# A fused encoder layer: sample groups between prompt groups in attention, transposes among the pooling products, shared rotary turning, dots from slab 4

### What does this kernel compute?

```python
def encoder_layer(x, ...):
    h = rms_norm(x, norm1_g)
    z = h @ w_in                      # -> pool (512) | q (8x64) | k (2x64) | v (2x64)
    mix = concat([pool_mixer(zp, pool_w, pool_scale),
                  gqa_attention(zq, zk, zv, q_norm_g, k_norm_g)])
    x = x + mix @ w_out
    return x + peer_ffn(rms_norm(x, norm2_g), peer_wq, peer_subkeys, peer_u, peer_v)

def pool_mixer(...):                  # 4 groups of 128 channels, windows 2, 4, 8, 16
    mean = (csg[:, hi] - csg[:, lo]) / (hi - lo)
    outs.append((mean - xf[..., sl]) @ pool_w[gi])

def gqa_attention(...):
    q = apply_axial_rope(rms_norm(q, q_norm_g), ang_r, ang_c) * ATTN_SCALE
    k = apply_axial_rope(rms_norm(k, k_norm_g), ang_r, ang_c)
    s = einsum('bqkgd,bskd->bkgqs', qblk, k)
    o = einsum('bkgqs,bskd->bqkgd', softmax(s), v)

def peer_ffn(...):                    # 8 heads, top 16 of 128 x 128 experts
    hid = einsum('cd,chkd->chk', xc, u[e])
    a = gelu(hid) * g
    out = einsum('chk,chkd->cd', a, v[e])
```

### Which lines change?

- The six groups of a pass go prompt, sample, prompt, prompt, prompt, sample; two of the evictions move with them.
- GpSimd turns the even tiles and VectorE the odd ones, with a scratch of its own.
- The five transposes of k and q are issued among the pooling products. Their evictions write the high part of q straight into its place in the features and VectorE makes the low part, so the copy and the split at the start of each pass are gone.
- The last pooling group's products are done within the first pass, in other PSUM banks.
- An exponential of one word is computed ahead of the transposes; the four passes are written out on TensorE where a loop ran three of them.
- The dots of VectorE begin in slab 4 with 5/3 in a slab, where 8/5 in a slab began in slab 0; one set of gate loads is issued two slabs earlier.

```diff
--- before.py
+++ after.py
...
-    return 8 * min(e + 1, 82) // 5 + 13 * max(e - 81, 0) // 5
+    return 5 * max(min(e - 3, 78), 0) // 3 + 13 * max(e - 81, 0) // 5
...
         qkr = view(A_, 13824, TT, QK)
-        qT_all = view(A_, 0, 4, TOK)
-        qTh, qTl = FTh[:, 3, :], FTl[:, 3, :]
         PTh, PTl = (view(w, 0, 2, 4, 2 * P) for w in (Wh_, Wl_))
         qpT = view(A_, 6144, 2, 2, TOK)
         xs = view(A_, 6144, TT, D)
         skT = view(A_, 15360, 16, P)
         xst = view(A_, 6144, KD, TOK)
-        pooled = view(B_, 0, 2, TOK)
+        pooled = [B_[:, 0:TOK], B_[:, TOK:2 * TOK], B_[:, 0:TOK], A_[:, 1024:1024 + TOK]]
         zn = view(B_, 1536, 2, QK)
         rt = view(B_, 2816, 2, 320)
+        rt_dve = view(A_, 0, 2, 320)
         gqk = B_[:, 3456:4096]
...
-        units = [(q, hh, t + i) for q, (t0, n) in enumerate(SEQ_TILES) for t in range(0, n, 2)
-                 for hh in range(2) for i in range(2)]
+        groups = [(0, 0, 0), (1, 0, 0), (0, 0, 1), (0, 2, 0), (0, 2, 1), (1, 0, 1)]
+        units = [(q, hh, t + i) for q, t, hh in groups for i in range(2)]
+        last_group = [max(g for g, x in enumerate(groups) if x[0] == q) for q in range(2)]
+        def rope_views(t, scratch):
+
+            src = zn[:, t % 2, :].rearrange("p (g a i) -> p g a i", a=2, i=16)
+            dst = qkr[:, t, :].rearrange("p (g a i) -> p g a i", a=2, i=16)
+            c = cos[:, t, :, :].unsqueeze(1).to_broadcast([P, 10, 2, 16])
+            s = sin[:, t, :, :].unsqueeze(1).to_broadcast([P, 10, 2, 16])
+            ta, tb = (scratch[:, i, :].rearrange("p (h g i) -> p h g i", g=2, i=16) for i in range(2))
+            lo, hi = (src[:, :, a, :].rearrange("p (h g) i -> p h g i", g=2) for a in range(2))
+            dlo, dhi = (dst[:, :, a, :].rearrange("p (h g) i -> p h g i", g=2) for a in range(2))
+            return ta, tb, ((lo, c, hi, s, ALU.subtract, dlo), (lo, s, hi, c, ALU.add, dhi))
+
         NG = len(units) // 2
...
                     load_v(e - v_first)
-                if e == v_first + 9:
+                if e == v_first + 7:
                     sp.wait_ge(g_out[1], 16 * 4 * (NBLK // 2))
...
                         act.wait_ge(mix_mm, 2 * (gi - 2) + q + 1)
-                    nc.scalar.activation(pooled[:, gi % 2, t0 * P:(t0 + n) * P], ps[:, q, 0:n * P],
+                    nc.scalar.activation(pooled[gi][:, t0 * P:(t0 + n) * P], ps[:, q + (6 if gi == 3 else 0), 0:n * P],
                                          ACT.Copy).then_inc(pool_ev, 1)
             def mix_out(gi):
                 for q, (t0, n) in enumerate(SEQ_TILES):
                     act.wait_ge(mix_mm, 2 * gi + q + 1)
-                    nc.scalar.activation(FTh[:, 4 + gi, t0 * P:(t0 + n) * P], ps[:, 2 + q, 0:n * P], ACT.Copy,
-                                         scale=pool_scale[:, gi:gi + 1]).then_inc(mix_hi, 1)
-
-            pooled_out(0)
-            for gi in range(1, 4):
-                pooled_out(gi)
-                mix_out(gi - 1)
-
+                    nc.scalar.activation(FTh[:, 4 + gi, t0 * P:(t0 + n) * P], ps[:, q + (6 if gi == 3 else 2), 0:n * P],
+                                         ACT.Copy, scale=pool_scale[:, gi:gi + 1]).then_inc(mix_hi, 1)
+
+            def flip_out(r):
+                act.wait_ge(qk_tr, r + 1)
+                dst, b, ok = (kTh, 6, k_hi) if r == 0 else (FTh[:, r - 1, :], 6 - 2 * (r % 2), q_hi)
+                nc.scalar.activation(dst[:, 0:512], ps[:, b, :], ACT.Copy).then_inc(ok, 1)
+                nc.scalar.activation(dst[:, 512:768], ps[:, b + 1, 0:256], ACT.Copy).then_inc(ok, 1)
+
+            nc.scalar.activation(exp_word, vecs[:, 0:1], ACT.Exp)
             act.wait_ge(zero_v, 2)
             nc.scalar.activation(Vh2, z[:, :, V_COL:V_COL + P].rearrange("p t (a b) -> p t a b", a=2),
                                  ACT.Copy).then_inc(v_parts, 1)
-            def take_pair(j):
-                nc.scalar.activation(qTh, qT_all[:, ds(j, 1), :].squeeze(1), ACT.Copy).then_inc(q_hi, 1)
-
-            for r in range(5):
-                if r == 1:
-                    mix_out(3)
-                act.wait_ge(qk_tr, r + 1)
-                dst, b, ok = (kTh, 4, k_hi) if r == 0 else (qT_all[:, r - 1, :], 4 + 2 * (r % 2), q_ev)
-                nc.scalar.activation(dst[:, 0:512], ps[:, b, :], ACT.Copy).then_inc(ok, 1)
-                nc.scalar.activation(dst[:, 512:768], ps[:, b + 1, 0:256], ACT.Copy).then_inc(ok, 1)
-                if r == 1:
-                    act.wait_ge(q_ev, 2)
-                    take_pair(0)
+            flip_out(0)
+            pooled_out(0)
+            flip_out(1)
+            pooled_out(1)
+            mix_out(0)
+            flip_out(2)
+            pooled_out(2)
+            mix_out(1)
+            flip_out(3)
+            mix_out(2)
+            flip_out(4)
...
                 t0, n = SEQ_TILES[q]
-                act.wait_ge(pv_mm, j * NG + (2 * q + 6))
+                act.wait_ge(pv_mm, j * NG + (last_group[q] + 3))
                 nc.scalar.activation(FTh[:, ds(j, 1), t0 * P:(t0 + n) * P].squeeze(1), ps[:, 6 + q, 0:n * P],
                                      ACT.Copy).then_inc(o_hi, 1)
             def pair(j, first=False):
-                if not first:
-                    act.wait_ge(qk_mm, j * NU)
-                    take_pair(j)
                 for u, (q, hh, t) in enumerate(units):
                     n = SEQ_TILES[q][1]
                     act.wait_ge(max_ok, j * NU + (u + 1))
                     act.wait_ge(p_tr, j * NU + (u + 1))
                     nc.scalar.activation(Pb[:, u % 4, 0:n * P], ps[:, u % 3, 0:n * P], ACT.Exp,
                                          bias=nmax[:, u:u + 1], accum_out=rsum[:, u:u + 1]).then_inc(exp_ok, 1)
+                    if first and u == 1:
+                        pooled_out(3)
+                    if first and u == 2:
+                        mix_out(3)
                     if u >= 3:
                         pt_out(j, u - 3)
                     elif not first:
                         pt_out(j - 1, NU + u - 3)
-                    if u in (0, 5) and not first:
+                    if u in (2, 5) and not first:
                         o_out(j - 1, u // 5)
...
             steps = Steps(pool, rope_step)
-            for t in range(TT):
-                pool.wait_ge(zn_ok, t + 1)
-                src = zn[:, t % 2, :].rearrange("p (g a i) -> p g a i", a=2, i=16)
-                dst = qkr[:, t, :].rearrange("p (g a i) -> p g a i", a=2, i=16)
-                ta = rt[:, 0, :].rearrange("p (h g i) -> p h g i", g=2, i=16)
-                tb = rt[:, 1, :].rearrange("p (h g i) -> p h g i", g=2, i=16)
-                c = cos[:, t, :, :].unsqueeze(1).to_broadcast([P, 10, 2, 16])
-                s = sin[:, t, :, :].unsqueeze(1).to_broadcast([P, 10, 2, 16])
-
-                def part(v, a):
-                    return v[:, :, a, :].rearrange("p (h g) i -> p h g i", g=2)
-
-                for first, second, op, o in ((c, s, ALU.subtract, 0), (s, c, ALU.add, 1)):
-                    steps.did(nc.gpsimd.tensor_tensor(ta, part(src, 0), first, ALU.mult))
-                    steps.step(nc.gpsimd.tensor_tensor(tb, part(src, 1), second, ALU.mult))
-                    ins = nc.gpsimd.tensor_tensor(part(dst, o), ta, tb, op)
-                    if o == 0:
+            for t in range(0, TT, 2):
+                pool.wait_ge(zn_ok, t // 2 + 1)
+                ta, tb, turns = rope_views(t, rt)
+                for a, c, b, s, op, dst in turns:
+                    steps.did(nc.gpsimd.tensor_tensor(ta, a, c, ALU.mult))
+                    steps.step(nc.gpsimd.tensor_tensor(tb, b, s, ALU.mult))
+                    ins = nc.gpsimd.tensor_tensor(dst, ta, tb, op)
+                    if op == ALU.subtract:
                         steps.step(ins)
-                    else:
-                        ins.then_inc(rope_ok, 1)
-                        pool.wait_ge(rope_ok, t + 1)
+                ins.then_inc(rope_ok, 1)
+                pool.wait_ge(rope_ok, t // 2 + 1)
+
             def scale(j):
...
             for t in range(TT):
-                if t >= 2:
-                    dve.wait_ge(rope_ok, t - 1)
+                if t >= 2 and t % 2 == 0:
+                    dve.wait_ge(rope_ok, t // 2)
                 steps.step(tt(zn[:, t % 2, :].rearrange("p (h d) -> p h d", d=64),
                               z[:, t, 0:QK].rearrange("p (h d) -> p h d", d=64),
                               rs10[:, 10 * t:10 * t + 10].unsqueeze(2).to_broadcast([P, 10, 64]), ALU.mult))
-                tt(zn[:, t % 2, :], zn[:, t % 2, :], gqk, ALU.mult).then_inc(zn_ok, 1)
+                ins = tt(zn[:, t % 2, :], zn[:, t % 2, :], gqk, ALU.mult)
+                if t % 2 == 0:
+                    ins.then_inc(zn_ok, 1)
+                    continue
+                steps.step(ins)
+                ta, tb, turns = rope_views(t, rt_dve)
+                for a, c, b, s, op, dst in turns:
```

(92 more changed lines are left out.)

### Where does the old version spend its time?

One profiled execution on the slowest core, in us unless ns is written; L12 is line 12 of the kernel. 1 busy time (PEld: TensorE's weight loads), 2 busy tenths in 40 slices (PEclk: granted clock), 3 DMA queues, 4 the chain that ended last, 5 costly groups with the idle time before them and its releaser, 6 DMA issues.

```text
span 2013.3 us, 28964 instructions
## 1 busy us (share of the span) xinstructions
PE 1963.7 (98%) x10186; PEld 1672.3 (83%) x10186; DVE 1625.2 (81%) x3120; ACT 986.8 (49%) x2052; POOL 796.7 (40%) x604
## 2 busy tenths in 40 slices
PE   7999998999899999999999999999999999999999
PEld 7977897988788888888888888778888888888887
DVE  3556425688999999999987777799989998998897
ACT  5255424323578778787878784322232223222321
POOL 0444200001333333323345555565545555554552
PEclk9988899999999999999999999999999999999999
DMA  6110212124888888989899999999999999999996
GB/s 261 42 35 1 111 46 105 68 96 141 278 306 290 295 306 304 305 295 334 296 317 377 372 379 411 391 388 395 389 406 393 406 404 395 404 379 407 403 391 226
DMA packets 203075, 581.23 MB, mean 289 GB/s; under 512 B 19904, under 2 KB 57152, under 8 KB 200640
## 3 DMA queue, kind: packets, MB, share of 16 engines
q0 software_dynamic: 73728, 268.47, 36.5%
q1 hardware_dynamic: 77616, 243.97, 31.9%
q10 hardware_dynamic: 51600, 67.12, 9.2%
HBM read 505.03 MB, written 74.45 MB: 288 GB/s over the span
## 4 chain that ended last, share of the span: by engine, by line
PE 64%; DVE 4%; ACT 3%; DMA 3%; issue 1%; ACTq 0%; POOL 0%; SPq 0%; DVEq 0%
PE ps L319 20%; PE ps L320 20%; PE ps L321 20%; PE ps L1404 5%; DMA g_dram<-arena_a 1%; ACT arena_a L658 1%; DMA arena_b<-g_dram 1%; ACT arena_a L662 1%; DMA ring_b<-in_u_rows,expert_ids 0%; DVE ring_a L1104 0%; DVE ring_b L1104 0%; DVE w_lo L1014 0%; ACT arena_b L704 0%; DVE arena_b L996 0%; DVE arena_b L993 0%
## 5 line engine op out<-in xcount | busy, mean ns | idle before, releaser
L319 PE MATMUL ps<-v_hi_slots,w_lo 128*128 128x512 f32 x1024 | 399.3, 390 | 6.3 <-DVE w_lo L1142 6.3
L321 PE MATMUL ps<-v_hi_slots,w_lo 128*128 128x512 f32 x1024 | 399.0, 390 | 0.0
L319 PE MATMUL ps<-feat_hi,w_hi 128*128 128x512 f32 (+1 forms) x936 | 360.4, 385 | 0.0
L320 PE MATMUL ps<-feat_lo,w_hi 128*128 128x512 f32 (+1 forms) x936 | 351.7, 376 | 0.0
L321 PE MATMUL ps<-feat_hi,w_lo 128*128 128x512 f32 (+1 forms) x936 | 351.4, 375 | 0.0
L685 ACT ACTIVATE w_lo<-arena_a 128x512 fp32r<-128x512 f32 x128 | 81.3, 635 | 501.6 <-PE ps L321 459.1
L797 POOL DMA_INDIRECT ring_a<-in_u_rows,expert_ids x86 | 116.6, 1356 | 338.1 <-DVE ring_a L1104 176.1
L319 PEld LDWEIGHTS ps<-v_hi_slots,w_lo 128*128 128x128 f32 x1024 | 192.7, 188 | 47.2 <-issue 5.6
L321 PEld LDWEIGHTS ps<-v_hi_slots,w_lo 128*128 128x128 f32 x1024 | 192.6, 188 | 40.1
L321 PEld LDWEIGHTS ps<-feat_hi,w_lo 128*128 128x128 f32 x936 | 176.4, 188 | 32.1
L319 PEld LDWEIGHTS ps<-feat_hi,w_hi 128*128 128x128 f32 x936 | 177.0, 189 | 28.4
(11 more groups left out here) (207 smaller groups left out, 4495.2 us busy)
## 6 DMA issues: line engine op xcount, KB each, us to landing
arena_a<-in_v SPq DMA_DIRECT2D x128, 512.0 KB
w_raw<-in_uT SPq DMA_DIRECT2D x85, 512.0 KB
g_dram<-arena_a ACTq DMA_DIRECT2D x64, 512.0 KB
gel_dram<-arena_b ACTq DMA_DIRECT2D x120, 256.0 KB
w_raw<-gel_dram SPq DMA_DIRECT2D x120, 256.0 KB
arena_a<-in_uT SPq DMA_DIRECT2D x43, 512.0 KB
w_raw<-in_w_all SPq DMA_DIRECT2D x17, 1024.0 KB, 5.6
arena_b<-g_dram SPq DMA_DIRECT2D x32, 512.0 KB
```

Source lines behind the costliest of these rows:

```text
L319: nc.tensor.matmul(out, lh, rh, start=first, stop=False)
L320: nc.tensor.matmul(out, lh, rl, start=False, stop=False)
L321: return nc.tensor.matmul(out, ll, rh, start=False, stop=last)
```

### How long did it take before?

| what | value |
|---|---|
| time before, median of 3 runs | 2006.67 us (2004.99 to 2014.74) |
| profiled execution, own time | 2015.25 us |
| profiled execution, span | 2013.3 us |
| TensorE (PE) busy | 1963.7 us, 98% |
| VectorE (DVE) busy | 1625.2 us, 81% |
| ScalarE (ACT) busy | 986.8 us, 49% |
| GpSimd (POOL) busy | 796.7 us, 40% |

### What happened to the run time?

The edit hardly moved the run time (-0.45%).

Twenty runs of the changed kernel have a median of 2002.57 us (1999.25 to 2011.21), twenty of the kernel before 2014.6 us (2003.34 to 2020.06). The ratio is 0.9955, with a 95% interval of 0.994 to 0.997. So the change wins about 9 us (0.45%) by the ratio, and 12 us by the two medians, which move more from one set of runs to the next; the ratio is used from here on. 18.5 us were forecast, the time lies 2.6 us above the range given, and a gain within 0.5% had been given a chance of 0.19.

What follows compares the result with a forecast made beforehand. Where the change acts, TensorE was taken to bound the kernel, partly by waits and partly by a lowered clock. Terms of 3 + 5 + 5 + 5.5 = 18.5 us led from 2006.7 to about 1988 us, range 1976 to 2000.

Steps and rivals of the forecast that it cites:

- The pooling stage: Pooling and transposes: two-engine turning, mixed transposes and the last group in the first pass fill TensorE gaps; 3 us.
- The starts of the attention passes: Pair boundaries in attention: no query copy and split, sample groups no longer follow one another; 5 us.
- The clock: 190 to 240 us: fewer gaps return a quarter to a third of roughly 17 us lost over the stage; 5 us.
- The dots: Slab stage: TensorE's 5.8 us wait for the first tile's gates nearly vanishes without dots before slab 4; 5.5 us.
- The rival: Attention: small products and waits keep clock near 0.50 longer, costing 25 us against 14 won, about 2018 us; chance 0.05.

### Why was the prediction wrong in size: the gate loads gave back what was not in the sum?

**The main cause.** The change wins about 20 us and loses 8 to 12 of them again through one line. This is the step of the prediction that failed: its sum had no term for the gate loads, which stand in the change, and so put them at nothing without a reason. What that line does is this: the first loads of the gates are issued seven slabs after the loads of the expert values `v` begin, instead of nine. There SyncE waits 18.5 us for the last stores of the gates, and the loads of the next expert weights stand behind that wait. ScalarE waits 15.3 us for the weights, VectorE for ScalarE, TensorE 7.4 us for VectorE, and the granted clock is 0.74 to 0.83 from 1270 to 1300 us. With that one line undone the kernel took 1995.8 us, a ratio to the kernel before of 0.9898 (0.9872 to 0.9925) against 0.9955 for the change as it was made: a gain of 20.5 us of about 2014 (18.5 us by the medians) instead of 9; with that line alone put into the kernel before it took 2023.49 us, a ratio of 1.0041 (1.0018 to 1.0065), 8 us slower. The distance between the last transposes of gates and the value stage tells the same without the noise of the rest: 266.3 us before, 274.8 changed, 265.8 with the line undone, 274.8 with the line alone. All six traces with the loads at seven slabs lie between 273.1 and 275.4 us. The loads were earlier, but what they wait for was not.

**The sum of the rest.** The prediction summed four terms to 18.5 us; without the early gate loads the kernel wins 20.5 us. That these two totals are close is in part luck, as the terms show: one was too small, half of another won nothing, and one is not a term of its own.

- *The pooling stage, taken at 3 us.* The prediction expected the mixing of transposes and pooling products, the turning on two engines, and the last pooling group inside the first pass to fill gaps. With only that last group put back ahead of the first pass the kernel took 2011.13 us, a ratio of 0.9993 (0.9973 to 1.0012) against 0.9955: 8 us. The term was too small because the fall of the clock behind the gap was not counted into it: before the change 28 matmuls started from 130 to 140 us, at a clock of 0.50, and 62 start there after it, at 1.00. With the group put back the clock there is 0.58, with 30 matmuls, and over all its runs time times mean clock (see below) rises by only 1.6 us, to 1985.8: the rest of the 8 us is clock.
- *The starts of the attention passes, taken at 5 us.* The prediction credited both the removed copy and split of the queries and the new place of the sample groups between the prompt groups. With the groups in their old order the kernel took 2006.22 us, 0.9959 (0.9939 to 0.9978), no different from the changed kernel: that half of the step failed. A copy and a subtraction of that size put back at three starts gave 0.9985 (0.9963 to 1.0006), 6 us, a size whose interval touches the changed kernel's. This part and the last pooling group cost 14 us when put back one at a time, more than the 9 us that pooling and attention win together (below), so the two sizes cannot be added.
- *The clock, taken at 5 us.* It is no term beside the others but the way in which most of them pay. The prediction took the low clock to cost roughly 17 us; a mean of 0.81 from 126 to 235 us comes to about 20. Time times mean granted clock is about the time that the kernel would take at full clock. Over all runs, time times mean granted clock is on average 1984.8 us for the kernel before and 1984.2 us for the changed one, while the mean clock went from 0.986 to 0.990: what the change saves in waits, the gate loads spend again, and what is left of the gain is clock. With the gate line undone it is 1979.3 us at a mean clock of 0.9915, so only about 5.5 us of that gain are waits saved. With the copies and subtractions put back it is 1984.1 us, so that loss is clock too. The Trainium skill (TensorE: Matmul & The Clock Gate, A second HAM failure mode: psum-queue depth-cycling) tells of a kernel whose TensorE idles briefly between groups of matmuls often enough that the clock swings between its two levels. This trace agrees: in attention before the change, windows of 10 us stand at 0.50, 0.52, 0.55 and 1.00, and no single wait of TensorE from 126 to 235 us is longer than 1.0 us.
- *The dots, taken at 5.5 us.* The prediction expected the wait of 5.8 us for the first gates nearly to vanish. It fell to 2.6 us, so 3.2 were won there. Another 3 us were won between the first and the fourth tile's gates, which had not been foreseen; 2.0 of them are three waits of TensorE for another result of VectorE, which the changed kernel no longer has and which return (1.6 us) when the dots begin in slab 0 again. With the dots begun in slab 0 again the kernel took 2011.57 us, 0.9995 (0.9974 to 1.0017), 8 us slower by the ratio, 6.4 us by the distances. The size was right, half of it for another reason.

**The slower side.** The rival, with a chance of 0.05 for a slower kernel, was a clock that stays low through the attention. The clock of the attention rose instead, from 0.81 to 0.95 in the two traces. Part of that is chance. The kernel with its gate line undone has the same code up to the slabs, and its profiled execution has these windows:

```profile
180.00:190.00 10.00, 10.00 (x34) 7.26 (x33) 3.55 (x10) 3.48 (x10) 3.12 (x3) 0.50 0.00 0
190.00:200.00 10.00, 10.00 (x53) 8.71 (x53) 4.33 (x12) 4.13 (x12) 3.31 (x4) 0.64 0.01 2
```

Attention ends at 228.5 us there, 10 us later than in the changed kernel's trace, with the same instructions. The old attention ends at 235.1 us in one trace and at 223.9 in another. So the 17 us by which the attention ends earlier in one pair of traces is not the gain of the stages up to there. From the ratios, with gate loads and dots equal on both sides (0.9995 with the dots from slab 0, against 1.0041 for the kernel before with early gate loads), pooling and attention together win about 9 us; each of the two ratios is known to about 0.2%, some 4 to 5 us.

**The time itself.** 1988 us was reckoned from three runs with a median of 2006.67 us. Further runs of the same kernel raised it to 2014.6, so the absolute miss of 14.6 us and the miss in the gain of 9.5 us are different numbers, and the second is the one that the steps explain.

What stays open: what makes the clock fall in one execution and not in another of the same attention code, and how far the removed copies count; the mixing of transposes with pooling products and the shared turning were not undone by themselves.

### What carries over to other kernels?

A load that is moved earlier wins nothing when what it waits for has not moved, and on an engine that issues its loads in the order of the program its wait holds every load behind it: look for the semaphore ahead of it and for who needs the next load. Price a gap on TensorE by the windows behind it, too: here a gap of 2.9 us was followed by 10 us at a clock of 0.50, which cost more than the gap. Where the clock differs from run to run, compare stages by distances between the same points of the program and whole kernels by many runs, and believe no single pair of traces for a stage that runs at a varying clock.

### What did the runs show of the hardware?

- The same instructions in attention ran at a mean clock of 0.95 in one execution (120 to 218 us) and of 0.83 in another, and ended 10 us apart. In the second, the clock fell to 0.50 at 170 us, and in the 4 us before that TensorE waited twice, for 0.55 and 0.17 us. The spread of the kernel before is one of clock as well: its fastest run (2003.2 us) had a mean clock of 0.991 and its slowest (2020.98 us) 0.982, and over 29 runs time times mean clock stays between 1981.9 and 1986.8 us. That it arises in the attention is likely but not shown, as only one run of each kernel has a trace.
- TensorE counts as busy for 10.00 of 10 us at a clock of 0.50, with 34 products started where 60 and more fit. The Trainium skill (Perfetto Trace Analysis, Identifying the Most-Contended Engine) warns that the busy share of matmuls is not a good measure of how close TensorE is to its peak; these rows agree.
- The later stages repeat closely between kernels: the last one, the products with the values, took 698.6 to 700.0 us in seven traces. In the eighth, with the last pooling group ahead of the first pass, it took 703.2 us; there TensorE waited once more, for 4.0 us, and the clock from 1310 to 1320 us was 0.66.
